# The lower half of each expert's second weight matrix loaded from ScalarE's DMA queue instead of SyncE's

### Which function is being tuned?

```python
h = xb @ w1[e] + b1[e]                      # w1[e]: 1024 x 2048, f32, 8 MiB
g = jnp.minimum(h[:, :D_FF], SWIGLU_LIMIT)
lin = jnp.clip(h[:, D_FF:], -SWIGLU_LIMIT, SWIGLU_LIMIT)
act = g * jax.nn.sigmoid(SWIGLU_ALPHA * g) * (lin + 1.0)
return act @ w2[e] + b2[e]                  # w2[e]: 1024 x 1024, f32, 4 MiB
```

### What does the change do?

SyncE no longer issues the lower half of w2 of the experts from the third on. ScalarE does, right behind its copy of the output of expert e, for expert e+2, which uses the same buffer. It does so in all pairs but the last, so that the last expert's lower half is issued once expert 29's output is copied. The first two experts' halves stay with SyncE. (The loop for further passes, which these inputs don't reach, keeps its loads on SyncE.)

```diff
-            with sp.Fori(0, PAIRS - 2) as i:
+            with sp.Fori(0, PAIRS - 1) as i:
                 for par in (1, 0):
-                    e = 2 * i + 2 - par
-                    others(0, e, par)
-                    last(0, (i + 1) * 2 + (1 - par), 1 - par)
-            others(0, NE - 3, 1)
-            last(0, NE - 2, 0)
-            others(0, NE - 2, 0)
+                    others(0, 2 * i + 2 - par, par)
             others(0, NE - 1, 1)
-            last(0, NE - 1, 1)
...
-            def pair(q, i):
+            def pair(q, i, load=False):
...
                     act.wait_ge(y_done, e + 1)
                     act.copy(ypair[CAP * par:CAP * par + CAP, 0:512], ps[0:CAP, YB, :]).then_inc(y_left_out, 1)
+                    if load:
+                        lower_half = a["w2"][bass.ds(2 * i + par + 2, 1), 4 * P:D, :]
+                        to, full_sem = (spare[:, :], spare_full) if par else (
+                            big[:, EXPERT_BIGS[BIGS - 1], :], big_full[EXPERT_BIGS[BIGS - 1]])
+                        act.dma_start(to, lower_half.rearrange("e (p k) n -> p (e k n)", k=4)).then_inc(full_sem, 16)
                 gathered(q * (PAIRS + 1) + i + 1, 1)
...
-            pair(0, 0)
-            with act.Fori(1, PAIRS) as i:
-                pair(0, i)
+            with act.Fori(0, PAIRS - 1) as i:
+                pair(0, i, load=True)
+            pair(0, PAIRS - 1)
```

### Where does the old version spend its time?

How to read it: one execution, slowest core, us unless ns; L and a number is a source line. 1 busy time by engine, 2 the same in 40 slices (tenths; PEclk the granted TensorE clock), 3 DMA queues, 4 the chain that set the end, 5 groups by cost and what they waited for, 6 DMA issues and landing times.

```text
span 1313.0 us, 16020 instructions
## 1 busy us (share of the span) xinstructions
PE 1250.1 (95%) x6448; PEld 646.5 (49%) x6448; DVE 395.9 (30%) x748; ACT 275.5 (21%) x460; POOL 212.8 (16%) x98
## 2 busy tenths in 40 slices
PE   7999999999999999999999999999999999999995
PEld 7989889999833333333333333333333333333332
DVE  3553482365841121202112121212112121211215
ACT  3434443333331010111101011110101011110102
POOL 5665167765400000000000000000000000000000
PEclk9999999999979999999999999999999999999998
DMA  9554675745859999999999999999999999999992
GB/s 325 181 169 135 209 239 175 217 136 198 308 230 418 426 427 430 427 428 430 427 429 430 426 430 428 427 430 429 426 430 428 427 430 427 429 429 427 429 428 85
DMA packets 76955, 464.82 MB, mean 354 GB/s; under 512 B 5137, under 2 KB 43589, under 8 KB 52240
## 3 DMA queue, kind: packets, MB, share of 16 engines
q1 hardware_dynamic: 75328, 459.18, 85.8%
q0 software_dynamic: 1520, 5.12, 1.2%
q10 hardware_dynamic: 72, 0.03, 0.0%
HBM read 461.52 MB, written 2.90 MB: 354 GB/s over the span
## 4 chain that ended last, share of the span: by engine, by line
PE 71%; DMA 22%; DVE 3%; ACT 2%; POOL 1%; issue 1%; SPq 0%; DVEq 0%; ACTq 0%
PE ps L1768 24%; DMA big<-in_w 22%; PE ps L1409 17%; PE ps L1813 11%; PE ps L1727 5%; PE ps L1391 3%; PE ps L1420 2%; PE ps L1713 2%; PE ps L1496 1%; PE ps L1786 1%; PE ps L1515 1%; PE ps L1720 1%; POOL ring_lo L559 1%; PE ps L1793 1%; PE ps L1763 0%
## 5 line engine op out<-in xcount | busy, mean ns | idle before, releaser
L1768 PE MATMUL ps<-big,xg 128*64 128x512 f32 x2048 | 468.6, 599 | 27.1 <-DMA big<-in_w 27.0
L1768 PEld LDWEIGHTS ps<-big,xg 128*64 128x64 f32 x2048 | 138.3, 137 | 321.9 <-issue 254.2
L559 POOL TENSOR_TENSOR ring_lo<-ring,w_hi 128x2048 fp32r<-128x2048 f32 x39 | 185.7, 4769 | 110.4 <-ACT w_hi L642 110.3
L1813 PE MATMUL ps<-big,actT 128*64 128x512 f32 x768 | 171.6, 596 | 2.0
L611 POOL TENSOR_TENSOR yacc<-yacc,ln 128x512 f32<-128x512 f32 x1 | 1.6, 1646 | 947.1 <-ACT yacc L850 947.1
L813 ACT ACTIVATE sg<-gm 128x512 f32<-128x512 f32 x32 | 20.2, 631 | 540.1 <-DVE gm L1288 540.1
L1288 DVE TENSOR_SCALAR gm<-ps 128x512 f32<-128x512 f32 x32 | 22.1, 692 | 316.1 <-PE ps L1768 316.1
L1813 PEld LDWEIGHTS ps<-big,actT 128*64 128x64 f32 x768 | 53.1, 137 | 105.3 <-issue 92.3
L1257 DVE TENSOR_TENSOR yacc<-ps,yacc 128x512 f32<-128x512 f32 x75 | 51.9, 692 | 150.8 <-PE ps L1727 142.4
L1248 DVE COPY ypair<-ps 64x512 f32<-64x512 f32 x32 | 22.2, 694 | 237.1 <-PE ps L1813 237.1
L642 ACT CAST w_hi<-ring 128x2048 fp32r<-128x2048 f32 x39 | 74.0, 1899 | 49.1 <-PE ps L1409 33.4
(11 more groups left out here) (300 smaller groups left out, 1113.1 us busy)
## 6 DMA issues: line engine op xcount, KB each, us to landing
big<-in_w SPq DMA_DIRECT2D x176, 2048.0 KB, 23.0
spare<-in_w SPq DMA_DIRECT2D x16, 2048.0 KB, 24.4
ring<-in_w_in SPq DMA_DIRECT2D x24, 1024.0 KB, 6.2
ring<-in_cache_mem_k SPq DMA_DIRECT2D x4, 1024.0 KB, 5.4
ring<-in_cache_mem_v SPq DMA_DIRECT2D x4, 1024.0 KB, 6.3
ring<-in_w_a_out SPq DMA_DIRECT2D x4, 1024.0 KB, 9.8
ring<-in_w_o SPq DMA_DIRECT2D x4, 1024.0 KB, 4.9
ring<-in_w_mk SPq DMA_DIRECT2D x2, 1024.0 KB, 5.4
```

The lines of the kernel that those rows point to most:

```text
L559: pool.tensor_tensor(ring_lo[:, SLOTS[key] % HR, :], slot(*key), w_hi[:, SPLITS.index(key) % 2, :].bitcast(F32), ALU.subtract)\
L1768: ins = pe.matmul(ps[CAP * hh:CAP * hh + CAP, b, :], xg[:, k, par, :], big[:, w1_big, SLOT * kk + 512 * p:SLOT * kk + 512 * p + 512], star ...
L1813: ins = pe.matmul(ps[CAP * dh:CAP * dh + CAP, YB, :], actT[:, kk, j, :], w[:, kk, 512 * dh:512 * dh + 512], start=False, stop=(j == 1 and ...
```

### How fast was the old version?

| what | before |
|---|---|
| median of three runs (lowest to highest) | 1312.07 us (1308.16 to 1313.53) |
| span of the profiled execution | 1313.0 us |
| TensorE busy | 1250.1 us, 95% |
| ScalarE busy | 275.5 us, 21% |
| moved by DMA | 464.82 MB |
| SyncE's hardware queue | 459.18 MB, 85.8% of 16 engines' span |
| chain that ended last | PE 71%, DMA 22%, DVE 3%, ACT 2% |

### What did the forecast say?

The prediction took DMA to bound the experts' stage, TensorE close behind. The lost 3.0 us advance and a lag up to 4.9 us put the last quarter 5.6 us late, taken as 4.5 us: 1316.5 us, range 1309 to 1328.

### Faster or slower?

The kernel needs nearly the same time, 0.33% more.

| | before | changed |
|---|---|---|
| median of 20 runs each | 1312.21 us | 1316.44 us |
| lowest to highest | 1308.16 to 1316.54 us | 1311.86 to 1320.38 us |
| span of the profiled execution | 1313.0 us | 1310.3 us |

The ratio is 1.0033, with a 95% interval of 1.0021 to 1.0045: the kernel became 4.2 us slower, and that is clear of the spread only because each side has 20 runs. The two profiled executions stand the other way round.

A forecast was written before the change was run, and what follows sets the result against it.

The forecast's parts named there:

- the experts' stage is bound by DMA and stays so: Experts' stage: engines full (share 1.01) at 428 GB/s, no byte removed, so the pair's period of 58.76 us stays.
- a lower half on its own queue pushes TensorE's next quarters of w1 back by up to 4.9 us: Experts' stage: w2's lower half shares the engines at once, delaying w1 quarters up to 4.89 us; TensorE lags once.
- the last expert's advance of 3.0 us: Last expert: TensorE started w1's last quarter near 1278.4 us, against 1281.4 in steady rhythm; this 3.0 us gain goes.
- The prediction's sum: Last expert's w1 quarter: 1281.4 - 58.76 + 4.9 + (58.76 - 2.27) = 1284.0 us, 5.6 us late.
- only partly there: End of kernel: TensorE's lag taken as less than full, so 4.5 us slower was forecast.
- ScalarE's issue costs nothing that shows: Experts' stage: ScalarE is idle most of the time, so issuing the transfers adds no visible time.
- feared loss of rate from two queues on the same engines: Experts' stage, 860 us: 420 instead of 428 GB/s would give 1333 us; slower by over 0.5% had 0.33 overall.

### Why was the prediction right?

The main cause is the order in which the weights arrive, not their rate and not what ScalarE pays. A lower half of w2 on ScalarE's queue passes the quarters of w1 that wait in SyncE's, TensorE falls behind the weights by up to one transfer (4.9 us), and at the end of the kernel, where nothing is left to wait for, it is still some 3 us behind. The kernel took 1316.4 us instead of 1312.2 us. With only the last six experts' lower halves on ScalarE's queue it took 1317.7 us, against 1310.95 us for the kernel before on the same chip; with the first twenty there and the last ten on SyncE's it took 1310.8 us. In the profiled executions the time from the arrival of the last weights to the end (below: the tail) was 29.4 us before and 32.5 us after; with the last six alone on ScalarE's queue it was 32.4 us, and with the first twenty alone 28.9 us.

**That the experts' stage is bound by DMA and stays so: right.** The engines moved 428 GB/s before and after, and a pair of experts took 58.76 us before and 58.74 us after. TensorE's lag did not stop the stream.

**That a lower half on its own queue pushes TensorE's next quarters of w1 back by up to 4.9 us: right.** Where ScalarE took over in mid-stage, the first affected expert's last quarter started 4.89 us behind the rhythm, and a transfer of ScalarE's landed 13.9 us after its issue instead of 24.5. While such a transfer was under way (1034 to 1043 us of the changed kernel) ScalarE's queue moved 2.08 MB and SyncE's 1.79 MB: about an even share, so that it took about 2 x 4.9 us, from some 3 us after its issue. The Trainium skill, "DMA: Bandwidth & Descriptors", section "Issuing engines are not separate DMA queues", says that transfers started by several engines run on the same 16 DMA engines and interleave. The trace agrees: the early landing of one is paid by the others, at an unchanged 428 GB/s.

**That the last expert's advance of 3.0 us goes: right, and enough by itself.** Before, the last expert's lower half came last of all, after everything TensorE needed sooner. With all loads on SyncE and that one transfer moved ahead of the expert's other five, the kernel took 1315.6 us, 0.32% more than the kernel before on the same chip (0.19% to 0.45%). TensorE waited 2.4 us for weights it had not waited for, and from the last wait of the pair before to the end it took 3.0 us more, the size that the prediction gave. Giving that place back to the changed kernel did not help (1316.1 us, 0.44% above the kernel before), since TensorE was then late for the other reason. The two causes don't add: either one alone gives about the whole loss. The prediction's sum treated them so: it let TensorE run the last pair behind its lag without waits, and came to 5.6 us for both and not to 3.0 + 4.9.

**The size: near, in part by luck.** The sum had the last expert's last quarter of w1 start 5.6 us late. It was then cut to 4.5 us for a lag "only partly there", a discount that no row carried. Measured were 4.2 us in the medians (an interval of 2.8 to 5.9) and 3.1 us in the tails of the profiled pair. The step of the sum that was off is that TensorE would wait in the last odd expert but one, as in each before it. It did not: the long waits come in every second pair (at 927.6, 1045.1 and 1162.5 us, experts 19, 23 and 27), so after the one at 1162.53 TensorE had a pair to catch up in. The same two quarters (experts 27 and 29) in the kernel before:

```profile
1163.81 3.65 PE L1768 MATMUL ps<-big,xg 128*64 128x512 f32 x16 [1.24 <-DMA big<-in_w]
...
1222.54 3.65 PE L1768 MATMUL ps<-big,xg 128*64 128x512 f32 x16 [1.24 <-DMA big<-in_w]
```

Taken from the last weights (1283.6 us before, 1277.8 us after), the fourth quarter of expert 27 started 1277.8 - 1162.5 = 115.3 us ahead of them, and before 1283.6 - 1163.8 = 119.8 us: 4.5 us late. Slower matmuls behind the wait added 5.35 - 3.65 = 1.7 us. In the next pair TensorE made good the 2.45 us that it used to wait there, which leaves 3.7 us; the position there, at the same quarter two experts on, is (1283.6 - 1222.5) - (1277.8 - 1220.1) = 3.4 us late, and 3.4 us late is also the last expert's w2. So the lag that reached the last pair was 3.4 us, where the sum had up to 4.9.

Why the waits skip a pair can be read in part. ScalarE issues a lower half once TensorE has finished an output, so a late TensorE makes the next issue late: the issues stand at 1030.81, 1093.05 and 1148.68 us, 62.2 and 55.6 us apart in a stream with a period of 58.74. So the issue ahead of the pair without a wait (expert 25's) came 3.5 us later in the stream than the one ahead of the long wait at 1045.08. That this is enough to spare TensorE the wait was not tried by itself.

The tails account for only part of the medians. Against the kernel before, the medians were 4.2 us higher (the change), 4.6 (the last transfer moved alone), 5.1 (the last one given back) and 6.8 (the last six alone), and the tails 3.1, 2.4, 2.6 and 3.0 us longer. The remaining 1.1 to 3.8 us show in no tail, and where they come from stays open. In the profiled executions the weights took 907 to 908 us from the start of the full rate to the last, whatever the kernel, while that start varied from 370.6 to 376.3 us.

**That ScalarE's issue costs nothing that shows: right.** An issue took 0.34 us, TensorE never waited for it, and the kernel with twenty of them took 0.1 us less than the one before (the interval is 1.8 us lower to 1.6 us higher).

**The feared loss of rate from two queues on the same engines did not come:** 428 GB/s with both.

### What carries over to other kernels?

Here a second hardware queue added no rate to DMA engines that were already full. It only let a transfer jump the line, and one that is needed last (here some 45 us after it had landed) should not jump ahead of those needed next. In a stage bound by DMA like this one a reordering hardly shows in mid-stream, where the pair's period stayed at 58.74 us; look at the end of the stream, at what comes last and how long the work behind it still is. And when undoing one of two suspects changes nothing, run each of them alone: here either sufficed.

### What did the runs show of the hardware that was not expected?

Around the end of a wait of TensorE of 2.9 us or more the granted clock mostly fell to one half, that is from 2.4 to 1.2 GHz, for a few us. The windows of the changed kernel around the wait that ended at 1045.08:

```profile
1040.00:1044.00 4.00, 1.13 (x6) 0.14 (x2) 0.00 (x0) 0.00 (x0) 0.00 (x0) 0.90 1.02 434
1044.00:1048.00 4.00, 2.92 (x8) 1.01 (x10) 0.00 (x0) 0.00 (x0) 0.00 (x0) 0.50 1.01 430
1048.00:1052.00 4.00, 4.00 (x14) 1.29 (x10) 0.79 (x2) 0.06 (x1) 0.00 (x0) 0.75 1.01 430
1052.00:1056.00 4.00, 4.00 (x25) 2.39 (x25) 1.79 (x4) 2.95 (x7) 0.00 (x0) 1.00 1.00 426
```

Sixteen matmuls then took 5.0 to 6.7 us instead of 3.65. In the kernel whose last ten experts stayed with SyncE, one wait of 3.93 us (at 934.19) had no fall behind it, and the next sixteen took 3.65 us. Waits of 1.0 to 1.3 us never had one. Where DMA sets the pace the fall costs nothing by itself; the last one before the end adds its 1.7 us to the lag.

The changed kernel also loads ScalarE's activation table fourteen times more in the experts' stage, which the kernel before did not do:

```profile
L807 ACT ACT_TABLE_LOAD x14 | 18.0, 1283 | 0.3
```

That is where ScalarE's 17.7 us more busy time come from (275.5 to 293.2 us on the page). The rewrite took the first pair into the loop, and the load is then done in each turn. ScalarE's DMA issues are not the reason: the kernel with the last six alone on ScalarE's queue has 11 such loads, all by 1004 us, in its first loop (twelve pairs, no issue), and none in its second, which issues. The Trainium skill, "ScalarE: Activation LUTs", section "What ACT_TABLE_LOAD costs", gives 1283 ns for a load, and the trace agrees. It stands in time in which ScalarE waits for TensorE (at 1064.25 us, right after an odd expert's end, with the next activation at 1082.36), so it costs no time here; the kernel with twenty transfers on ScalarE has nine of these loads and was no slower than the one before. A kernel with the new queue and the first pair still ahead of the loop was not run.
